# Retention beside the attention steps: one step earlier, and the two products of each head side by side

**Profiler page.** The page is one execution under the profiler, slowest core; times in us unless marked ns, Lnnn a source line. Parts: engine busy times, 40 slices in busy tenths (PEclk is TensorE's granted clock), DMA queues, the critical chain, the costliest instruction groups (busy, mean ns, idle before and its releaser), DMA issues.

```text
span 3463.3 us, 52254 instructions
## 1 busy us (share of the span) xinstructions
PE 3283.2 (95%) x21464; PEld 3011.0 (87%) x21464; DVE 1978.7 (57%) x2613; ACT 1083.7 (31%) x1588; POOL 525.1 (15%) x537
## 2 busy tenths in 40 slices
PE   6999999999699989999999999999988999999998
PEld 6999878978598979998789998799767988899986
DVE  5677564565555766775657774625566566522235
ACT  2211352244322252112531113523442223511134
POOL 2000110003234430001100001100213434200010
PEclk8999999999799999999999999999988999999999
DMA  5334343210000043443434434421000002222135
GB/s 203 122 145 149 135 142 134 88 36 3 26 1 10 7 160 112 155 145 120 138 132 146 152 127 144 158 82 44 24 28 1 1 10 75 92 74 81 63 110 164
DMA packets 62899, 323.81 MB, mean 93 GB/s; under 512 B 8784, under 2 KB 12688, under 8 KB 43408
## 3 DMA queue, kind: packets, MB, share of 16 engines
q1 hardware_dynamic: 62736, 321.52, 26.4%
HBM read 318.18 MB, written 3.31 MB: 93 GB/s over the span
## 4 chain that ended last, share of the span: by engine, by line
PE 81%; DVE 10%; DMA 3%; ACT 3%; issue 2%; POOL 1%; SPq 0%; DVEq 0%; ACTq 0%; POOLq 0%
PE PS L2004 42%; PE PS L2087 14%; PE PS L1331 7%; DMA wo<-in_wo 3%; PE PS L2015 3%; PE PS L648 2%; PE PS L670 2%; DVE wo_lo L2391 1%; ACT wo_hi L2192 1%; DVE macc L1845 1%; PE PS L595 1%; PE PS L658 1%; PE PS L1324 1%; PE PS L1282 1%; DVE LK L1683 1%
## 5 line engine op out<-in xcount | busy, mean ns | idle before, releaser
L2004 PE MATMUL PS<-h_hi,wi_hi 128*128 128x384 f32 (+1 forms) x3360 | 799.9, 310 | 21.7 <-issue 13.5
L2004 PE MATMUL PS<-h_lo,wi_hi 128*128 128x384 f32 (+1 forms) x3360 | 797.7, 309 | 0.0
L2004 PE MATMUL PS<-h_hi,wi_lo 128*128 128x384 f32 (+1 forms) x3360 | 797.7, 309 | 0.0
L2004 PEld LDWEIGHTS PS<-h_hi,wi_hi 128*128 128x128 f32 x3360 | 526.7, 188 | 25.2 <-issue 16.1
L2004 PEld LDWEIGHTS PS<-h_lo,wi_hi 128*128 128x128 f32 x3360 | 526.7, 188 | 0.6
L2004 PEld LDWEIGHTS PS<-h_hi,wi_lo 128*128 128x128 f32 x3360 | 526.5, 188 | 0.6
L2087 PE MATMUL PS<-wo_hi,a_hi 128*128 128x512 f32 x968 | 393.3, 406 | 20.3 <-DVE wo_lo L2391 13.3
L2391 DVE TENSOR_TENSOR wo_lo<-wo,wo_hi 128x1024 fp32r<-128x1024 f32 x208 | 256.1, 1231 | 265.0 <-ACT wo_hi L2192 264.0
L2087 PE MATMUL PS<-wo_hi,a_lo 128*128 128x512 f32 x968 | 378.5, 391 | 0.0
L2087 PE MATMUL PS<-wo_lo,a_hi 128*128 128x512 f32 x968 | 378.4, 391 | 0.0
L1845 DVE SCALAR_TENSOR_TENSOR macc<-wm,csil,macc 128x512 f32<-128x512 f32 x476 | 366.3, 769 | 16.9
(11 more groups left out here) (302 smaller groups left out, 4627.4 us busy)
## 6 DMA issues: line engine op xcount, KB each, us to landing
wi<-in_wi SPq DMA_DIRECT2D x88, 1024.0 KB, 5.0
wo<-in_wo SPq DMA_DIRECT2D x176, 512.0 KB, 3.5
wm<-in_wm SPq DMA_DIRECT2D x36, 2048.0 KB, 7.9
wi<-in_win SPq DMA_DIRECT2D x24, 1024.0 KB, 5.0
wo<-in_wout SPq DMA_DIRECT2D x32, 512.0 KB, 3.5
x<-in_x SPq DMA_DIRECT2D x1, 2048.0 KB, 26.4
wq<-in_wq SPq DMA_DIRECT2D x2, 1024.0 KB, 4.7
out_y_sample<-x SPq DMA_DIRECT2D x4, 512.0 KB, 5.7
```

The source lines that it names most:

```text
L2004: mm = pe.matmul(PSF[0:cols, at:at + GW[g]], st, h[g][:, k, :], start=(k == 0 and q == 0), stop=(k == KD - 1 and q == 2))
```

**Old kernel.**

- time, median of 3 runs: 3464.42 us (3464.15 to 3465.07)
- the profiled execution: 3465.07 us
- span of its instructions: 3463.3 us, so 1.8 us lie around it
- attention steps 9 to 39, first layer: about 783 to 892 us
- the same, second layer: about 2473 to 2582 us
- granted TensorE clock, mean: 0.978

**Reference program.**

```python
def retention_chunkwise(q, k, v, s0, log_gamma):      # both directions z, chunks n of 128 tokens
    ...
    scores = jnp.einsum('bznihd,bznjhd->bznhij', q, k) * dmask[None, :, :, None]
    inner = jnp.einsum('bznhij,bznjhe->bznihe', scores, v)
    kv_chunk = jnp.einsum('bznjhd,zhj,bznjhe->nbzhde', k, zeta, v)
    ...
    s_fin, r_before = lax.scan(step, s0, kv_chunk)    # R * g_chunk + kv
    cross = jnp.einsum('bznihd,zhi,nbzhde->bznihe', q, xi, r_before)
    return (inner + cross).reshape(B, Z, N, H, dv), s_fin
```

**Patch.**

`TURN_STEP` goes from 14 to 13 and `OUT_STEP` from 20 to 19, `ROT_STEP` stays: all of the retention from `k_turn` on is one attention step earlier on TensorE, VectorE and ScalarE. In `ret_out` the two loops become one: for each direction and head the `inner` product is followed at once by the `cross` product into the same columns. The number of instructions is the same; what waits for what is the same. GpSimd's and SP's lists are unchanged. (The changed file is 7 lines shorter below the edit, so its line 730 is the old 732, and 733 the old 739.)

```diff
-ROT_STEP, TURN_STEP, OUT_STEP = 9, 14, 20
+ROT_STEP, TURN_STEP, OUT_STEP = 9, 13, 19
...
-                def dst(d, h):
-                    ft, pr = divmod(h, 2)
-                    return PS[:, 6 + pr, (2 * d + ft) * HD:(2 * d + ft + 1) * HD]
-
                 for d in range(2):
                     for h in range(NH):
-                        mm = pe.matmul(dst(d, h), Sm[:, h, d, :], retv[:, t, h * HD:(h + 1) * HD],
-                                       start=(d == 0 and h < 2), stop=(t == NL and d == 1 and h >= 2))
-                if t < NL:
-                    for d in range(2):
-                        for h in range(NH):
-                            ft, pr = divmod(h, 2)
-                            r = slice(pr * HD, (pr + 1) * HD)
-                            mm = pe.matmul(dst(d, h), qxi[t % 2][r, d, ft, :], Rall[r, t, d, ft, :], start=False,
-                                           stop=(d == 1 and h >= 2))
+                        ft, pr = divmod(h, 2)
+                        r = slice(pr * HD, (pr + 1) * HD)
+                        dst = PS[:, 6 + pr, (2 * d + ft) * HD:(2 * d + ft + 1) * HD]
+                        mm = pe.matmul(dst, Sm[:, h, d, :], retv[:, t, h * HD:(h + 1) * HD], start=True,
+                                       stop=(t == NL))
+                        if t < NL:
+                            mm = pe.matmul(dst, qxi[t % 2][r, d, ft, :], Rall[r, t, d, ft, :], start=False, stop=True)
                 mm.then_inc(S["ro_mm"].sem, 1)
```

**Outcome.** The edit cost 2.7% of the run time.

The changed kernel takes 3555.64 us (median of 4 runs, 3547.84 to 3570.89), the kernel before 3464.74 us in the runs beside it (3464.15 to 3466.21). The ratio is 1.0267, with a 95% interval of 1.0229 to 1.0305: 92 us slower, between 79 and 106. The profiled execution took 3561.86 us.

What follows compares the result with a forecast made beforehand. TensorE, busy 95% of the span, was taken as the bound: 11.9 + 57.7 - 3.5 - 1.1 = 65.0 us a layer, 130 for two, on 3465.07 gives 3595 us; range 3486 to 3655, likeliest 3565 to 3655.

Steps and rivals of the forecast that it cites:

- The move: Retention one step earlier: 2.8 us standstill in step 13, 1.19 - 1.12 = 0.07 us a layer with the clock unchanged.
- one rival's upper edge: Half clock already from step 13's standstill: 26 us more of doubled work, 3646; shares 0.55 with half clock from first `ret_out`.
- The interleaving: Latent tiles in `ret_out`: 5.92 us instead of 2.94, so 2.98 more a tile, 11.9 us a layer.
- The bound from below: `ret_out`: a change of rows costs 0.11 us, as within a form; only pairing is lost, 0.9 us a tile.
- the rival of cheap changes: `ret_out`: frequent changes of rows cost 0.11 us each, 7.3 us, 3472; chance 0.05.
- The clock: From first `ret_out`, half clock without recovery: 57.7 us of TensorE work a layer takes twice as long; chance 0.55.
- short falls: Clock falls in each new `ret_out` and returns right behind it: 35.7 us a layer, 3536; chance 0.22.
- The waits of 3.52 us: TensorE's wait ahead of `values(32)`: a slower TensorE covers VectorE, so 3.52 us a layer go.
- The clock that holds: Clock stays full, TensorE having no idle time in `ret_out`: 12.0 us a layer, 3489; chance 0.14.

Runs made afterwards that it cites:

- e_shift: Kernel before with only TURN_STEP 13 and OUT_STEP 19, `ret_out` as before: 3475.25 us, ratio 1.0016.
- e_pairs: Changed kernel, but interleaved by pairs of heads: two `inner` products, then their two `cross` products, four times a tile: 3492.75 us, ratio 1.0062.
- e_wide: Changed kernel, but each `cross` product contracts over all 128 rows instead of its head's 64: 3480.70 us, ratio 1.0033.
- e_one: Kernel before (constants 14 and 20) with the interleaving in tile 0 alone: 3509.85 us, ratio 1.0106.
- e_fill: Changed kernel plus one unread product of 128 rows and 256 columns ahead of each `inner` product of a latent tile: 3527.56 us, ratio 1.0176.
- e_last: Kernel before (constants 14 and 20) with the interleaving in tile 3 alone, the last latent one: 3494.19 us, ratio 1.0073.
- e_half: Changed kernel, but a latent tile's `inner` product contracts over 64 of 128 tokens, on its `cross` product's half of the rows: 3466.13 us, ratio 0.9996.

**Why the prediction came out as it did.**

**The move** was as forecast where the clock is left out: the wait of 2.67 us in step 13 for VectorE's line 1055 (forecast 2.8), no wait ahead of `values(24)`, and 0.98 us more in the tail (forecast 1.19). That the standstill itself brings the clock down was named as one rival's upper edge; it did, but for 10 and 7 us only, with the clock back at 816 us, and so cost about 6 us by the ratio of e_shift (8 by the stage), not the 26 a layer of a fall that lasts. It was no fixed 7 to 10 us either: behind the same standstill e_pairs stood at half for 17 us (805.4 to 822.4), and e_wide in its second layer for 16.

**The interleaving** was as forecast: 0.73 us for each pair of products (0.74), 5.8 us a tile (5.92), 24 us in all. The bound from below, 0.11 for a change, is refuted, and with it the rival of cheap changes. One reason given beside it was wrong: the halves do not cease to pair up because both passes of a product use the same one. Here it made no difference to the sum.

**The clock** is the step that failed in size. The forecast took half clock without recovery from the first `ret_out` to the end, 57.7 us of work a layer at twice its time, 115 in all. The clock did fall in the first `ret_out`, but it came back, once in the first layer and three times in the second (twice in the rows, and once more from 2663 us to `values(32)`). And half the clock is not twice the time: plain steps took 1.85 times as long, interleaved tiles 0.617 / 0.363 = 1.7 times. By the mean clock 161 us more than before stood at half, and 0.46 of that is 74. The 74 include the falls behind the standstill, which the forecast had at nothing. The forecast of 130 us more became 92, and the measured 3556 lies in the stretch of short falls, 3500 to 3565, to which the prediction gave 0.22, not in the 3565 to 3655 to which it gave 0.55; from the first `ret_out` to `values(32)` the first layer grew by 50 us and the second by 40, where 65 each were forecast. The waits of 3.52 us were to vanish behind a slow TensorE; 1.34 and 1.04 us stayed.

**The rivals.** The time lies between that of short falls (3536) and the forecast (3595), nearer to the former, and so does the mechanism: the clock returned now and then, but not right behind each tile, as e_one's falls of 44 and 48 us behind a single one show. The clock that holds (3489) is refuted in the changed kernel, but e_fill shows it to be a real second way: with the clock held, only the list was paid. What spoke for the fall in the profile before, the twenty one-column matmuls of the earlier trace rows with TensorE busy throughout, was the right row to go by. The row that spoke against it, the single wait of 1.5 us behind which the clock held at 782.0 to 785.4, was less sure than it looked: behind the same wait e_one stood at half for 3.4 us (788.0 to 791.4) and e_last for 7 (788.0 to 795.0). One profiled execution shows that the clock can hold, not that it will.

**What to carry to other kernels.**

Read a list of small matmuls for its changes between 64 and 128 rows, not for its count: here each pair of changes cost 0.3 us over the distance within a form, and products of one form belong together, even if that splits a pair that adds to the same place. Where TensorE's list has no slack, a place that streams little can be paid twice, once in the list and once by the clock in whatever follows, so look at the granted clock behind the place and not at its own duration. Before moving a consumer one step earlier, move its producer too: of the same one-step move, one half cost 6 us and the whole gained 11.

**What the runs showed of the hardware.**

- A fall of the clock outlived its cause by 44 and 48 us with TensorE shown as busy without a gap, in code that runs at full clock when nothing stands ahead of it (e_one). The standstill of 2.7 us was followed by 7 to 17 us at half and no more.
- The same code does not always make the clock fall: in e_pairs the first tile was followed by 27 us at half in the first layer and by none in the second.
- 27 us of useless wide products made the changed kernel 28 us faster (e_fill).
- 64-row products on the two halves lie side by side even with other 64-row products between them: eight passes in 0.45 us (e_half).
- Half the clock cost 1.85 times the time in plain steps and 1.7 times where the changes of rows dominate.
